# Three row spreads made on the chip instead of by transfers, and an order of work with some expert steps earlier

## What was changed

The gain of the FFN norm for the last tiles, `gains[2]`, is copied by ScalarE from `gains[1]` instead of being loaded a second time. The 32 normed sample rows are spread to four groups of partitions by eight identity matmuls of TensorE, straight into `x_normed`, instead of by three transfers and a copy of VectorE. The gain of the final norm is loaded as 4 rows (16 KB) and spread to 128 partitions by two matmuls and two copies of ScalarE, instead of being loaded 128 times. DVE_STEPS, DVE_BY and PE_BY have some expert steps at earlier points of the mixer; the steps themselves are the same.

```diff
+GAIN_Y_AFTER = HEADS[1][3]
+SAMPLE_ROWS_AT = FIRST[0] - LEAD + 4
...
@@ order_of_banks
+            if g and head == GAIN_Y_AFTER:
+                jobs.extend(("gain_y", half) for half in range(2))
...
-... d3 r1 d3 d17 g1 d10 ... r2 d24 g1 d24 r1 d2 r1 d1 r1 d1 r1 d3 r1 d1 g1 r5 ...     (DVE_STEPS)
+... d3 r1 d20 g1 d10 ... r2 d24 g1 d25 r1 d2 r1 d1 r1 d1 r1 d3 r1 g1 r5 ...
-... 8, 34, 54, 63, 64, 70, 90, 90, ... 142, 146, 146, 146, 146, 148, 148, 154, 154, 156, 159, ...     (DVE_BY)
+... 8, 34, 54, 63, 64, 77, 90, 90, ... 142, 147, 147, 147, 147, 149, 149, 155, 155, 157, 159, ...
-... 1, 1, 2, 2, 3, 4, 4, 5, ... 8, 8, 8, 9, 10, 10, ... 20, 21, 22, 23, 23, 24, 24, 24, 24, 25, ...     (PE_BY)
+... 1, 1, 2, 2, 3, 3, 4, 4, 5, ... 8, 8, 8, 9, 9, 10, 10, ... 20, 20, 21, 21, 21, 21, 22, 23, 24, 24, 24, 24, 24, 24, 25, ...
...
@@ SyncE
             sp.wait_ge(att_done, 5)
-            sp.dma_start(gains[2], a["norm_ffn"].broadcast_to([128, D])).then_inc(ld_gain, 16)
...
             load_w(OUT_1 + 4, Q_1 + 4)
-            sp.wait_ge(xs_ready, 1)
-            for s in range(1, 4):
-                sp.dma_start(xs[NS * s:NS * (s + 1), :], xs[0:NS, :]).then_inc(spread_x, 16)
             load_w(Q_1 + 4, Q_1 + 8)
             sp.wait_ge(out_c, 16 * H)
-            sp.dma_start(gain_y, a["norm_final"].broadcast_to([128, D])).then_inc(ld_gain_y, 16)
+            sp.dma_start(gain_y[0:4, :], a["norm_final"].broadcast_to([4, D])).then_inc(ld_gain_y, 16)
...
@@ TensorE
+            def sample_rows():
+                pe.wait_ge(u_free, FIRST[0])
+                pe.wait_ge(xs_ready, 1)
+                for half in range(2):
+                    for s in range(4):
+                        ins = pe.matmul(xn_now[NS * s:NS * (s + 1), half * 512:(half + 1) * 512], ident[0:NS, 0:NS],
+                                        xs[0:NS, half * 512:(half + 1) * 512], start=True, stop=True, skip_group_check=True)
+                ins.then_inc(xn_ready, 1)
+
+            def final_gain():
+                pe.wait_ge(ld_gain_y, 16)
+                for half in range(2):
+                    p = job(("gain_y", half))
+                    pe.matmul(p[:, :], sel[:, 0, :], gain_y[0:4, half * 512:(half + 1) * 512], start=True, stop=True).then_inc(pp_full, 1)
...
@@ experts, ahead of group n of v
+                    if n == SAMPLE_ROWS_AT:
+                        sample_rows()
...
             for head in HEADS[1]:
                 query_head(1, head)
+                if head == GAIN_Y_AFTER:
+                    final_gain()
...
@@ VectorE, dot_product at the first product of a tile
-                    else:
-                        dve.wait_ge(spread_x, 48)
-                        dve.tensor_copy(xn_now[:, :], xs).then_inc(xn_ready, 1)
                     dve.wait_ge(xn_ready, EO[t] + 1)
...
@@ ScalarE, after the sample state
+            act.wait_ge(ld_gain, 32)
+            act.wait_ge(att_done, 5)
+            A(gains[2], gains[1], ACT.Copy).then_inc(gain_kept, 1)
...
@@ ScalarE, after query_head(1, GAIN_Y_AFTER)
+                    for half in range(2):
+                        filled(act, ("gain_y", half))
+                        A(gain_y[:, half * 512:(half + 1) * 512], bank(("gain_y", half))[:, :], ACT.Copy).then_inc(free(("gain_y", half)), 1)
```

More of the change, by code:

```diff
@@ L215 @@
          "sample": (1, slice(MAX_P, MAX_W), [(6, ALL)])}
-DVE_STEPS = ("r8 d6 r1 d3 r1 d3 r1 d3 r1 d3 r1 d3 d17 g1 d10 r1 d4 r1 d1 r1 d3 r1 d2 r1 d2 r1 d4 r1 d2 g1 d2 r1 d4 r2 d24 g1 d24 r1 d2 r1 d1 "
[4 rows of a table removed]
-DVE_BY = [0, 0, 0, 0, 0, 0, 0, 0, 0, 0, 0, 0, 0, 0, 0, 0, 0, 0, 0, 0, 0, 0, 0, 0, 0, 0, 0, 0, 0, 0, 0, 0, 0, 0, 0, 0, 0,
[5 rows of a table removed]
-PE_BY = [0, 0, 0, 0, 0, 0, 0, 0, 0, 0, 0, 0, 0, 0, 0, 0, 0, 0, 0, 0, 0, 0, 0, 0, 0, 0, 0, 0, 0, 0, 0, 0, 0, 0, 0, 0, 0,
[7 rows of a table removed]
+DVE_STEPS = ("r8 d6 r1 d3 r1 d3 r1 d3 r1 d3 r1 d20 g1 d10 r1 d4 r1 d1 r1 d3 r1 d2 r1 d2 r1 d4 r1 d2 g1 d2 r1 d4 r2 d24 g1 d25 r1 d2 "
[4 rows of a table added]
+DVE_BY = [0, 0, 0, 0, 0, 0, 0, 0, 0, 0, 0, 0, 0, 0, 0, 0, 0, 0, 0, 0, 0, 0, 0, 0, 0, 0, 0, 0, 0, 0, 0, 0, 0, 0, 0, 0, 0, 0,
[5 rows of a table added]
+PE_BY = [0, 0, 0, 0, 0, 0, 0, 0, 0, 0, 0, 0, 0, 0, 0, 0, 0, 0, 0, 0, 0, 0, 0, 0, 0, 0, 0, 0, 0, 0, 0, 0, 0, 0, 0, 0, 0, 0,
[7 rows of a table added]
 ACT_STEPS = ("g5 f1 g4 f1 g1 f1 g4 f1 g3")
@@ L447, in build @@
         x_sums, sumsq2, rstd2, xn_ready, xs_ready = sem("x_sums"), sem("sumsq2"), sem("rstd2"), sem("xn_ready"), sem("xs_ready")
-        spread_x = sem("spread_x")
+        gain_kept = sem("gain_kept")
         scores_read, picked, picked_v = sem("scores_read"), sem("picked"), sem("picked_v")
@@ L1214, in final @@
                 if EO[t] == 0:
-                    dve.wait_ge(ld_gain_y, 16)
+                    for half in range(2):
+                        evacuated(dve, ("gain_y", half))
                 step(dve.reciprocal(rstd[0:rows, 2, t:t + 1], ss[0:rows, 2, t:t + 1]))
@@ L1228, in dot_product @@
                         dve.wait_ge(rstd2, which + 1)
-                        dve.wait_ge(ld_gain, 16 * (which + 1))
+                        if which == 2:
+                            dve.wait_ge(gain_kept, 1)
+                        else:
+                            dve.wait_ge(ld_gain, 16 * (which + 1))
                         dve.scalar_tensor_tensor(out=xn_now[:, :], in0=x[:, t, :], scalar=rstd[:, 1, t:t + 1], in1=gains[which],
                                                  op0=ALU.mult, op1=ALU.mult).then_inc(xn_ready, 1)
-                    else:
-                        dve.wait_ge(spread_x, 48)
-                        dve.tensor_copy(xn_now[:, :], xs).then_inc(xn_ready, 1)
                     dve.wait_ge(xn_ready, EO[t] + 1)
@@ L1864, in _ @@
             dve.reciprocal(rstd[:, 1, 3:5], ss[:, 1, 3:5]).then_inc(rstd2, 1)
-            dve.wait_ge(ld_gain, 48)
+            dve.wait_ge(gain_kept, 1)
             dve.scalar_tensor_tensor(out=xs[0:NS, :], in0=x[0:NS, 0, :], scalar=rstd[0:NS, 1, 0:1],
```

## What the kernel has to compute

```python
def rmsnorm(x, gain):
    x32 = x.astype(jnp.float32)
    y = x32 * lax.rsqrt(jnp.mean(x32 * x32, axis=-1, keepdims=True) + EPS)
    return (y * gain.astype(jnp.float32)).astype(x.dtype)

def peer_ffn(xn, w_query, keys1, keys2, u_tab, v_tab):      # PEER_HEADS 8, top 16
    ...
        experts = e1 * N_KEYS + e2
        gate = jax.nn.softmax(top_sc, axis=-1)
        u_sel = u_tab[experts]
        act = jax.nn.gelu(jnp.einsum('nd,nhkd->nhk', xt, u_sel).astype(jnp.float32), approximate=False)
        z = (gate * act).astype(xt.dtype)
        return jnp.einsum('nhk,nhkd->nd', z, v_tab[experts])

# reference, for the prompt (xp) and in the same way for the samples (xs)
    mo, C1, n1, m1, bf1 = hybrid_mixer(rmsnorm(xp, norm_mix[l]), *mix_w, C0, n0, m0, b0)
    xp = xp + mo
    xp = xp + peer_ffn(rmsnorm(xp, norm_ffn[l]), w_query[l], keys1[l], keys2[l], u_experts[l], v_experts[l])
    ...
    y_prompt = rmsnorm(xp, norm_final)
```

## Where the time went without the edit

| what | us |
|---|---|
| time before, median of 3 runs | 1610.63 (1609.94 to 1611.43) |
| span of the profiled execution | 1810.9 |
| TensorE busy | 1110.1 (61%) |
| VectorE busy | 1030.4 (57%) |
| GpSimd busy | 1084.8 (60%) |
| ScalarE busy | 272.6 (15%) |

### Profiler output for the unedited kernel

One profiled execution on the slowest core, in us unless ns is written; L12 is line 12 of the kernel. 1 busy time (PEld: TensorE's weight loads), 2 busy tenths in 40 slices (PEclk: granted clock), 3 DMA queues, 4 the chain that ended last, 5 costly groups with the idle time before them and its releaser, 6 DMA issues.

```text
span 1810.9 us, 16579 instructions
## 1 busy us (share of the span) xinstructions
PE 1110.1 (61%) x5557; PEld 544.0 (30%) x5557; DVE 1030.4 (57%) x2682; ACT 272.6 (15%) x656; POOL 1084.8 (60%) x1180
## 2 busy tenths in 40 slices
PE   9977999897778889953333377433333334433355
PEld 8974444365654755620000011100000000000001
DVE  5577756457565684765667865565665444444420
ACT  3422343221210332210000000000000001000000
POOL 5334356555456545666756766666666666666663
PEclk9988999899778879986665578766555566556557
DMA  7887899999998999999989999999999999999997
GB/s 241 327 308 258 324 338 377 365 341 344 402 345 310 366 345 391 411 389 376 382 333 358 390 364 383 366 372 371 366 370 370 367 370 372 380 368 370 370 369 274
DMA packets 178652, 643.92 MB, mean 356 GB/s; under 512 B 21728, under 2 KB 21736, under 8 KB 178440
## 3 DMA queue, kind: packets, MB, share of 16 engines
q0 software_dynamic: 156672, 570.49, 81.7%
q1 hardware_dynamic: 21320, 70.28, 10.8%
q10 hardware_dynamic: 576, 2.10, 0.3%
HBM read 637.24 MB, written 5.16 MB: 355 GB/s over the span
## 4 chain that ended last, share of the span: by engine, by line
PE 32%; DVE 21%; POOL 17%; another core or an unknown queue 14%; issue 12%; DMA 1%; ACT 1%; SPq 0%; DVEq 0%; POOLq 0%; ACTq 0%
PE pp L763 14%; POOL ring L721 8%; DVE ring L1239 6%; PE y L1056 5%; PE pp L773 4%; POOL w_ring L721 2%; POOL act_T L721 2%; DVE w_ring L1239 2%; POOL C_sample L721 2%; PE pp L842 2%; DVE act_T L1239 2%; DVE C_sample L1239 1%; POOL keys_T L721 1%; PE pp L1013 1%
## 5 line engine op out<-in xcount | busy, mean ns | idle before, releaser
L721 POOL DMA_INDIRECT ring<-in_u_experts,expert_idx x316 | 304.5, 964 | 281.1 <-issue 79.0
L721 POOL DMA_INDIRECT ring<-in_v_experts,expert_idx_by_token x342 | 329.3, 963 | 219.9 <-remote 90.5
L1239 DVE SCALAR_TENSOR_TENSOR ring<-ring,x_normed 128x1024 f32<-128x1024 f32 x316 | 372.9, 1215 | 134.3 <-DMA ring<-in_u_experts,expert_idx 105.5
L1056 PE MATMUL a<-ring,z_columns 128*32 128x512 f32 x660 | 213.3, 956 | 178.9 <-DMA ring<-in_v_experts,expert_idx_by_token 106.6
L763 PE MATMUL pp<-act_T,w_ring 128*128 128x128 f32 (+2 forms) x1216 | 281.7, 393 | 12.7 <-ACT act_T L1920 4.8
L1056 PE MATMUL y<-ring,z_columns 128*32 128x512 f32 x792 | 229.8, 772 | 77.5 <-DMA ring<-in_v_experts,expert_idx_by_token 49.3
L763 PEld LDWEIGHTS pp<-act_T,w_ring 128*128 128x128 f32 x1216 | 191.4, 203 | 103.4 <-issue 94.4
L1056 PE MATMUL a<-w_ring,z_columns 128*32 128x512 f32 x124 | 77.3, 967 | 78.1 <-DMA ring<-in_v_experts,expert_idx_by_token 48.6
L773 PE MATMUL pp<-w_ring,act_T 128*128 128x128 f32 (+1 forms) x832 | 111.1, 294 | 22.0 <-issue 10.7
L1056 PEld LDWEIGHTS a<-ring,z_columns 128*32 128x32 f32 x660 | 36.8, 146 | 271.6 <-issue 270.8
L773 PEld LDWEIGHTS pp<-w_ring,act_T 128*128 128x128 f32 (+1 forms) x832 | 103.6, 189 | 35.5 <-issue 33.4
(11 more groups left out here) (355 smaller groups left out, 1802.5 us busy)
## 6 DMA issues: line engine op xcount, KB each, us to landing
w_ring<-in_w_all SPq DMA_DIRECT2D x100, 512.0 KB
ring<-in_w_all SPq DMA_DIRECT2D x12, 512.0 KB, 9.6
ring<-in_v_experts,expert_idx_by_token POOLq DMA_INDIRECT x342
ring<-in_u_experts,expert_idx POOLq DMA_INDIRECT x316
x_res<-in_x_prompt SPq DMA_DIRECT2D x4, 512.0 KB, 15.7
C_sample<-in_state_C SPq DMA_DIRECT2D x4, 512.0 KB
out_C_s<-C_sample ACTq DMA_DIRECT2D x4, 512.0 KB
out_y_p<-x_res SPq DMA_DIRECT2D x16, 128.0 KB
```

The lines of the kernel that those rows point to most:

```text
L721: pool.indirect_dma_start(out=slot[s], out_offset=None, in_=a["u_experts"] if kind == "u" else a["v_experts"], in_offset=bass.IndirectOffs ...
L1056: ins = pe.matmul(total[low:low + 32, half * 512:(half + 1) * 512], zcols[:, part % 2, lo:lo + 32], rhs, start=False, stop=True, skip_grou ...
L1239: dve.scalar_tensor_tensor(out=slot[s], in0=slot[s], scalar=1.0, in1=xn_now[:, :], op0=ALU.mult, op1=ALU.mult, accum_out=dots[:, part % 4, ...
```

## Timing with the edit

Run time stayed within half a per cent, up by 0.38%.

The kernel became slower: 1615.46 us median (1610.78 to 1619.83) against 1609.64 us (1605.45 to 1611.75) for the kernel before, 16 runs of each, ratio 1.0038, 95% interval [1.0028, 1.0048]. The prediction was 1606.0 us, within 1600.5 to 1611.5, with a chance of 0.59 for faster by over 0.2% and of 0.11 for slower by over 0.2%; the measured time lies above that range, on the other side of before.

A forecast was written before the change was run, and what follows sets the result against it. The prediction took transfers to bound the kernel. From 1610.6 us it subtracted 3 us for the removed bytes and 1.5 us for the new order, giving 1606.0 us, range 1600.5 to 1611.5.

The forecast's parts named there:

- That transfers bound the kernel: Between 600 and 800 us of the profiled execution, DMA share 0.97 then 1.02; each byte removed lets later gathers start sooner.
- That 1.43 MB less are worth 2.5 to 3.5 us: Removed loads and transfers, at 2.78 us per MB, are 3.5 us of a timed execution; 2.5 to 3.5 us come back.
- That the new work is off the path, and that the spread of the final gain adds some 2 us to the mixer's end: After the mixer, engines have slack; at its end, two matmuls and two copies for the final gain add some 2 us.
- That eight matmuls for the sample rows are harmless: After the mixer, VectorE loses a 1.22 us copy but waits about 6 us for TensorE; slack and gathers in flight cover it.
- That the new order is worth 0 to 4 us, 1.5 in the likeliest case: Earlier expert steps free slots sooner, so gathers fill the hole at 100 to 200 us, DMA share 0.84; 0 to 4 us.
- The way to the other side: In the mixer, TensorE stalls at an earlier v group or the sample products, gathers starve: 1614 us; slower had chance 0.11.

## Looking back

### Why the prediction was wrong

The main cause: the two matmuls that spread the final gain were put into TensorE's order in the mixer, ahead of groups of v that the gathers were waiting for, and the banks that they filled were emptied by ScalarE only behind a gate step with two table loads. The group of v behind them came 7.7 us later, GpSimd waited 10.45 us for it instead of 2.79, and the transfers then lacked 7.9 us at 420 GB/s. With that one spread taken back, and the other two and the new order kept, the kernel took 1602.28 us, 0.30% less than before (1608.03 us in the runs beside it); with that spread alone in the kernel before it took 1612.64 us, 0.28% more. With the same work put one head later in the queries, where ScalarE copies the banks at once, TensorE did not stand still and the kernel took 1609.18 us, as before (ratio 1.0002, interval 0.9988 to 1.0016): by these ratios the standstill is about half of the loss, and what the matmuls cost without it was not measured by itself.

- *That transfers bound the kernel.* Right, and more strictly than the profile told: the later profiled executions show 419 GB/s in most slices, and what a stretch below it lacks is not caught up later at a higher rate. The profile that the prediction read had a span of 1810.9 us, with transfers near 370 GB/s. At that rate its DMA shares of 0.97 and 1.02 between 600 and 800 us did not show how little TensorE has to spare there: at 419 GB/s TensorE was busy 9.84 to 10.00 of each 10 us at a clock of 1.00 from 640 to 690 us. And a byte taken out need not let a gather start sooner: in these 50 us GpSimd waited 11.2 us for TensorE to free slots.
- *That 1.43 MB less are worth 2.5 to 3.5 us.* The bytes went (643.92 MB became 642.50 MB). The kernel with 0.92 MB less and no spread of the final gain was 0.30% faster (interval 0.17 to 0.44%, 2.7 to 7.1 us); 0.92 MB are 2.2 us at 419 GB/s, so the size is plausible, but it was not measured apart from the order. With the final gain spread on the chip nothing of it came back: the time was 1.0038 of before with the rest of the change, and 1.0028 with that spread alone.
- *That the new work is off the path, and that the spread of the final gain adds some 2 us to the mixer's end.* This step failed, in two ways. The size was off: the matmuls alone took 2.23 us, but then came a standstill of 3.01 us behind ScalarE's gate step, and 32 matmuls took 10.44 us instead of 8.00, the granted clock at half for some 7 us of it: 7.7 us and not 2. And the place was misjudged: a delay on TensorE there delays not only the mixer's end but also the groups of v between the query matmuls, whose slots GpSimd needs at once. What such a delay costs depends on the gathers in flight: a wait of GpSimd of 5.34 us passed without a dip in the kernel before, where gathers of u issued just ahead took 13.9 us to land (median), and one of 5.82 us in the kernel after, with 8.7 us, took the transfers from 419 to 354 GB/s for 10 us. The wait of 10.5 us left a hole in either case, of 6.2 us where landing took 12.6 us and of 7.9 us where it took 8.7. So the parts of the change do not add up: the final gain's spread cost 0.28% alone and 0.68% on top of the others. The link to the gathers in flight is read off seven executions; no run tested it.
- *That eight matmuls for the sample rows are harmless.* Right in effect. They took 1.9 us (824.3 to 826.2 us), not 6: the 772 ns that the estimate took for each are the mean of matmuls that overlap (792 of them were busy 229.8 us together, 0.29 us each). VectorE waited 8.2 us for them once; and the transfers stayed at 412 to 420 GB/s from 800 to 860 us. No run has them alone.
- *That the new order is worth 0 to 4 us, 1.5 in the likeliest case.* Within that range, at its lower end: alone in the kernel before it took 1609.55 us, a ratio of 0.9995 [0.9981, 1.0010]. It filled 6.0 us of transfers between 100 and 300 us, and 6.7 us were lost again between 400 and 500 us.
- *The way to the other side* was named as a stall of TensorE at an earlier group of v or at the wait for the sample products. TensorE did stall and the gathers did starve behind slots not freed, but at the banks of the final gain. That its 1614 us come near the measured 1615.46 us is chance.

The table loads stand in the trace of before as well, behind the same scores, where TensorE did not wait for them; they took 1.28 us each. The Trainium skill ("ScalarE: Activation LUTs", section "What ACT_TABLE_LOAD costs") gives about 1283 ns for the load, which this trace agrees with, and about 1380 ns more for a drain; here the first load began 0.02 us after the operation ahead of it had ended and the function ran right behind it, so the drain does not show.

The hole explains most of the difference between the kernels with the final gain spread and loaded in the profiled executions, and not all of it in the medians. The span with the final gain loaded again is 1599.9 us, with it spread 1609.4 us: 9.5 us, of which the hole from 640 to 670 us is 9.4 us, less 1.1 us that the same stretches lack without the spread ((33 + 9 + 6)/420 x 10), less 1.2 us for 0.5 MB saved: about 7 us. The ratios differ by 0.68%, 11 us; the profiled execution of the kernel after was among its shorter ones (1611.13 us against a median of 1615.46 us), and what its longer executions add was not seen.

### What to carry to other kernels

A transfer replaced by work on the chip is only cheaper if that work falls where its engine has time: in a kernel bound by transfers, 0.5 MB of a load are 1.2 us at 419 GB/s, and 2.2 us of matmuls in a busy TensorE order, with the standstill behind them, made the next group of v 7.7 us late. Before putting a small matmul between two larger ones, read what the engine that empties its bank does next in its own order; a gate step with table loads there made a standstill of 3.01 us, and the granted clock fell as well. And when a profiled span is far from the timed median (1810.9 against 1610.63 us here), do not read slack from it: here transfers at 370 GB/s hid that TensorE had none between 640 and 690 us. Read also how much is in flight before counting on it to cover a wait: the same wait of 10.5 us left holes of 6.2 and 7.9 us.

### What the runs showed of the hardware

- Two matmuls with a contraction of only 4 rows, and a pause behind them, cost TensorE more than their length. Behind 2.23 us of them and 3.01 us of standstill the same 32 matmuls took 10.44 us instead of 8.00: the granted clock was 0.50, the lower of its two levels (1.2 and 2.4 GHz), from 647 to 653 us. Behind such matmuls without a standstill the 32 took 9.49 us, with 0.50 from 660 to 662 us. So 1.49 of the 2.44 us came without any pause.
- The transfer rate has a plateau of 418 to 420 GB/s in all seven executions profiled after the first, with and without loads among the gathers: in the kernel before it was 419 both at 600 to 690 us, with 6.82 of 37.71 MB in the queue of the loads, and at 1000 to 1200 us, with 0.13 of 83.76 MB.
